# Hybrid encoder block: order of the value products and the probability turns on TensorE in band attention

## The chip, the cores and the metric

One NeuronCore of one Trainium2 chip runs the whole block in one program. The metric is the device time of one execution in microseconds (us), here the median of three runs.

## The reference

The input is x of 1024 tokens by 1024 channels, float32. The block is RMS-norm, one combined input projection, two groups of heads, one output projection with a residual, then RMS-norm, a SwiGLU feed-forward layer (2816 hidden columns) and a second residual. One head group is a gated DeltaNet of four heads of 128. The other, which the change is about, is band attention with 8 heads of 64:

```
q, k = rms_norm per head;  chunks of 64 tokens; a chunk sees itself and the 8 chunks before it
scores = einsum('bcqhd,bckhd->bchqk', qc, kb) * Dh**-0.5
scores = where(valid, scores + bias[rel position clipped to +-128], -1e30)
p      = softmax(scores);   out = einsum('bchqk,bckhd->bcqhd', p, vb)
```

## The kernel before

The kernel is written engine by engine: each engine has one hand-written queue that it works off in order, and semaphores are the only tie between them. Stages follow each other: input norm and projections up to some 371 us, attention to some 481 us, DeltaNet, output projection, feed-forward.

**How attention is tiled.** A unit v is a pair of heads and a tile of 128 queries; there are NV = 32, eight for each of four pairs (`unit_of`, line 386). The query tiles of a pair come in the order 0, 7, 1, 6, 2, 5, 3, 4 (`TILE_ORDER`). With at most five key tiles of 128 per query tile, the even units of a pair have 1, 2, 3 and 4 key tiles and the odd ones 5. Each unit goes through these steps, for its two heads s = 0 and 1:

- `att_scores` (line 1676, TensorE, matmuls at L1684): q times k of each key tile into PSUM. It waits until the unit before has had its bias, since all units use the same PSUM banks.
- bias, mask and row maximum (VectorE, L1546), from PSUM into SX, which has room for UNITS = 3 units. It waits for the scores and for the turn of the unit three before.
- exponential with row sum (ScalarE, L821), then the reciprocal of both heads' sums (VectorE, L1560).
- scaling by the reciprocal (GpSimd, L731), in place in SX, one instruction per head.
- `att_turn` (line 1689, TensorE, L1699 and for a fifth key tile L1704): transposes of the probabilities into PSUM. Head 0 waits for its scaling and for VectorE's copy of the unit before; head 1 for its scaling and ScalarE's copy of the unit before; the fifth tiles for ScalarE's copy of the unit before's fifth tiles.
- copies of the turned tiles from PSUM to PT, which is double-buffered by unit: head 0 by VectorE (L1551), head 1 by ScalarE (L1070), the fifth tiles of both heads by ScalarE (L1073).
- `att_pv` (line 1707, TensorE, L1716): V times the turned probabilities, two heads side by side in one bank. It waits for all of the unit's copies and for the copy of the product before it.
- the product's copy to PROJ (VectorE, L1556).

**What sets the order.** TensorE's order is the loop at line 2004: in iteration v the scores of unit v+2, the turn of unit v, the product of unit v-1. VectorE's loop (line 1532) is, in iteration v: bias of v for both heads, copy of the turned head 0 of v-2, copy of the product of v-3, reciprocal of v. ScalarE's (line 1063): both exponentials of v, then its copies of v-2. GpSimd's (line 728) scales unit after unit. The waits of these steps, in short:

```
att_turn:  scaled >= 2v+s+1;  s=0: pt0 >= v;  s=1: pt1 >= copied_count(v-1, 1);  fifth tiles: pt1 >= copied_count(v, 0)
att_pv(v): pt0 >= v+1;  pt1 >= copied_count(v+1, 0);  ao >= v + AO0
```

SP's queue holds the bias loads, all issued as attention starts, and two units of output weights that wait until the 16th tile of scores has its bias (line 528). After the loop TensorE waits for the last copies and starts the DeltaNet stage (line 2012 on); ScalarE, VectorE and GpSimd wait there for the last copy of a product (`ao`; lines 1075, 1562 and 605).

Of the kernel before, what the change touches and what calls it, by code (L numbers as in the profile page):

```python
# [112 lines left out]
def ge(eng, sem, value):  # L113

    if isinstance(value, int) and value <= 0:
        return
    eng.wait_ge(sem, value)
# [19 lines left out]
def hymba_block(nc, x, units, gain_mix, gain_q, gain_k, bias_rev, gain_att, conv_w, a_log, dt_bias,  # L137
                gain_dn, gain_ffn, w_gate, w_up, w_down, bias_ext, bias_rows, kept, hidden, down_t, out):
    with ExitStack() as ctx:
# [60 lines left out]
        with ExitStack() as stack:  # L200
# [6 lines left out]
            [("pad_s", [P, 2, 2, 4, HALF], F32), ("UVD", [P, 2, 4, HALF], F32)])  # L207
        ctx.enter_context(nc.sbuf_tensor("region1", [P, 2 * KT * T], F32))
        _, BIAS, SX, PT = att
        DG, DB, KS, EX, DD, BR, PP, WT, VNEW, OSQ, ORS, STATE, NL, KB, VBD, IN, QD, KD, UT, TT = dna  # L210
        WO = outs[0]
# [174 lines left out]
        def unit_of(v):  # L386
            qb = TILE_ORDER[v % NT]
            nt = min(qb + 1, BAND)
            return v // NT, qb, nt, qb + 1 - nt
# [7 lines left out]
        def main(v):  # L397
            return min(unit_of(v)[2], 4)

        def tail(v):  # L400
            return unit_of(v)[2] > 4

        def turned_cols(v, s):
            return slice((16 + 4 * s) * P, (16 + 4 * s + main(v)) * P)
# [4 lines left out]
        def copied_count(v, part):  # L409
            return v + sum(map(tail, range(v))) + part  # L410

        def sx(v, s):
            return SX[:, 2 * (v % UNITS) + s, 0:unit_of(v)[2] * P]
# [8 lines left out]
        def turned(v, first, n):  # L422
            return PT[:, v % 2, first * P:(first + n) * P]
# [46 lines left out]
        with nc.Block() as block:  # L470
# [1205 lines left out]
            def att_scores(pe, v):  # L1676

                pair, qb, nt, kb0 = unit_of(v)
                ge(pe, A["biased"], 2 * v)
                for j in range(nt):  # L1680
                    for s in range(2):
                        first = score_cols(v, s).start + j * P
                        rows = slice(s * DHA, (s + 1) * DHA)
                        mm = pe.matmul(ps_cols[:, first:first + P], PROJ[rows, Q0 + pair, qb * P:(qb + 1) * P],  # L1684
                                       PROJ[rows, K0 + pair, (kb0 + j) * P:(kb0 + j + 1) * P], start=True, stop=True)
                        if j == nt - 1:
                            mm.then_inc(A["scores"], 1)

            def att_turn(pe, v):
                for s in range(2):  # L1690
                    pe.wait_ge(A["scaled"], 2 * v + s + 1)
                    if v >= 1:
                        if s == 0:
                            pe.wait_ge(A["pt0"], v)
                        else:
                            pe.wait_ge(A["pt1"], copied_count(v - 1, 1))
                    for j in range(main(v)):
                        first = turned_cols(v, s).start + j * P
                        mm = pe.transpose(ps_cols[:, first:first + P], sx(v, s)[:, j * P:(j + 1) * P], ident[:, :])  # L1699
                    mm.then_inc(A["turned"], 1)  # L1700
                if tail(v):
                    ge(pe, A["pt1"], copied_count(v, 0))
                    for s in range(2):
                        mm = pe.transpose(ps_cols[:, (24 + s) * P:(25 + s) * P], sx(v, s)[:, 4 * P:5 * P], ident[:, :])  # L1704
                    mm.then_inc(A["turned"], 1)

            def att_pv(pe, v):

                pair, qb, nt, kb0 = unit_of(v)
                pe.wait_ge(A["pt0"], v + 1)  # L1710
                pe.wait_ge(A["pt1"], copied_count(v + 1, 0))
                pe.wait_ge(A["ao"], v + AO0)
                for j in range(nt):
                    for s in range(2):
                        first = (kb0 + j) * P + s * DHA
                        mm = pe.matmul(ps_cols[s * DHA:(s + 1) * DHA, PV_COLS], PROJ[:, V0 + pair, first:first + DHA],  # L1716
                                       turned(v, 4 * s + j if j < 4 else 8 + s, 1), start=(j == 0), stop=(j == nt - 1))
                mm.then_inc(A["pv"], 1)
# [234 lines left out]
            def _(pe):  # L1953
# [50 lines left out]
                for v in range(NV):  # L2004
                    if v + 2 < NV:
                        att_scores(pe, v + 2)
                    att_turn(pe, v)
                    if v >= 1:
                        att_pv(pe, v - 1)
                att_pv(pe, NV - 1)  # L2010

                pe.wait_ge(A["biased"], 2 * NV)
# [107 lines left out]
```

## Time and profile before

| what | us |
|---|---|
| median of three runs (lowest to highest) | 1481.87 (1481.31 to 1483.17) |
| the profiled execution: its time, its span | 1482.93, 1481.2 |
| TensorE matmuls busy, weight loads busy | 1394.6 (94%), 1168.5 (79%) |
| GpSimd, VectorE, ScalarE busy | 793.5 (54%), 755.5 (51%), 588.5 (40%) |
| attention: first scores to last product | 371.5 to 481.3 |

Busy shares of the whole span average over stages. A row of a timeline gives start and length in us, engine, source line, operation and the tiles written and read; in square brackets how long the engine had been idle before and what it waited for. PE is TensorE, PEld its weight loads, DVE VectorE, ACT ScalarE, POOL GpSimd. Matmuls are pipelined and a group's end is modelled, so the busy time of a group reaches a little into the next. A granted clock of 1.00 is 2.4 GHz, 0.50 is 1.2 GHz.

### The profile page before, as it was taken

What the parts mean: (1) busy time and instruction counts of PE and PEld (TensorE: products, weight loads), DVE (VectorE), ACT (ScalarE), POOL (GpSimd) and SP (SyncE); (2) the same over time, 40 slices, a digit from 0 to 9 for tenths busy, and PEclk for the clock granted to TensorE, in tenths of its full rate; (3) what the DMA queues carried; (4) which work ended last, traced back from release to release, by engine and by line L of the source; (5) the groups of instructions that cost most, each with busy time, mean ns of one, the idle gap of its engine ahead of it and who ended that gap; (6) DMA issues with size and microseconds to landing.
All of it is one profiled execution on the core that took longest, in us unless ns stands there. A gap on an engine that the chain in (4) does not pass through costs nothing.

```text
span 1481.2 us, 20626 instructions
## 1 busy us (share of the span) xinstructions
PE 1394.6 (94%) x7678; PEld 1168.5 (79%) x7678; DVE 755.5 (51%) x1142; ACT 588.5 (40%) x956; POOL 793.5 (54%) x582
## 2 busy tenths in 40 slices
PE   5999999999899789999998679999999999899999
PEld 5888888888777578888887568888888888688887
DVE  5322145540575476768436565555555555434652
ACT  5455257720565243334223323333333333354441
POOL 6233322221898635633403468888778877455542
PEclk9999999999899899999999899999999999999999
DMA  5311111110200001002122024444444444786664
GB/s 186 115 42 42 43 45 46 52 43 19 83 2 2 0 12 61 0 0 100 43 100 74 26 78 171 164 163 164 163 164 164 163 163 164 246 303 225 195 192 154
DMA packets 45321, 154.52 MB, mean 104 GB/s; under 512 B 5800, under 2 KB 5808, under 8 KB 38200
## 3 DMA queue, kind: packets, MB, share of 16 engines
q1 hardware_dynamic: 43888, 149.74, 28.7%
q10 hardware_dynamic: 1352, 3.70, 0.7%
q8 instruction: 51, 0.84, 0.2%
q14 instruction: 30, 0.25, 0.1%
HBM read 113.29 MB, written 42.75 MB: 105 GB/s over the span
## 4 chain that ended last, share of the span: by engine, by line
PE 80%; DVE 7%; POOL 4%; ACT 4%; issue 3%; DMA 1%; ACTq 0%; DVEq 0%; SPq 0%; POOLq 0%
PE ps L1907 24%; PE ps L335 19%; PE ps L1932 14%; PE ps L346 5%; PE ps L1816 2%; PE ps L1684 2%; PE ps L1858 2%; POOL SX L731 2%; PE ps L1716 1%; PE ps L1852 1%; DVE TT L1283 1%; PE ps L1699 1%; PE ps L322 1%; PE ps L1739 1%; PE ps L1665 1%
## 5 line engine op out<-in xcount | busy, mean ns | idle before, releaser
L335 PE MATMUL ps<-HT,SPLIT 128*128 128x512 f32 (+1 forms) x1488 | 325.6, 378 | 0.3 <-POOL SPLIT L287 0.3
L335 PEld LDWEIGHTS ps<-HT,SPLIT 128*128 128x128 f32 x1488 | 267.6, 190 | 50.9 <-POOL SPLIT L287 0.4
L1932 PE MATMUL ps<-S,HI 128*128 128x512 f32 x616 | 191.6, 392 | 5.8 <-DVE LO L1417 5.8
L780 POOL TENSOR_TENSOR S<-RAB,S 128x512 fp32r<-128x512 f32 x77 | 105.8, 1376 | 102.1 <-ACT S L967 101.6
L285 POOL CAST SPLIT<-RAW 128x1024 fp32r<-128x1024 f32 x31 | 32.8, 1059 | 230.5 <-PE ps L335 125.4
L1932 PEld LDWEIGHTS ps<-S,HI 128*128 128x128 f32 x616 | 116.7, 190 | 30.5 <-issue 6.2
L1907 PE MATMUL ps<-S,WR 128*128 128x512 f32 x528 | 125.7, 394 | 9.1 <-POOL WR L633 6.7
L1907 PEld LDWEIGHTS ps<-S,WR 128*128 128x128 f32 x528 | 100.7, 191 | 31.1 <-POOL WR L633 7.1
L1907 PE MATMUL ps<-HI,WR 128*128 128x512 f32 x352 | 113.6, 393 | 8.1 <-DVE LO L1306 8.1
L1932 PE MATMUL ps<-S,LO 128*128 128x512 f32 x308 | 120.6, 392 | 0.0
L1907 PE MATMUL ps<-HI,WX 128*128 128x512 f32 x352 | 115.7, 390 | 3.9 <-POOL WX L633 3.1
L1417 DVE TENSOR_TENSOR LO<-RAB,HI 128x512 fp32r<-128x512 f32 x77 | 61.6, 809 | 103.6 <-ACT HI L964 103.6
L633 POOL TENSOR_TENSOR WR<-RAWG,WR 128x512 fp32r<-128x512 f32 x44 | 64.4, 1473 | 67.3 <-ACT WR L922 67.3
L731 POOL TENSOR_SCALAR SX<-SX,row_inv 128x640 f32<-128x640 f32 (+4 forms) x64 | 93.9, 1486 | 9.0 <-DVE row_inv L1560 8.9
L964 ACT ACTIVATE HI<-RAB 128x512 fp32r<-128x512 f32 x77 | 48.7, 633 | 114.7 <-PE ps L1932 65.6
L1907 PEld LDWEIGHTS ps<-HI,WR 128*128 128x128 f32 x352 | 66.9, 190 | 22.4 <-POOL WR L633 8.5
L1907 PEld LDWEIGHTS ps<-HI,WX 128*128 128x128 f32 x352 | 66.1, 188 | 18.7 <-POOL WX L633 5.1
L287 POOL TENSOR_TENSOR SPLIT<-RAW,SPLIT 128x1024 fp32r<-128x1024 f32 x31 | 75.2, 2426 | 2.5
L633 POOL TENSOR_TENSOR WX<-RAWU,WX 128x512 fp32r<-128x512 f32 x33 | 43.2, 1324 | 59.1 <-ACT WX L922 59.1
L1907 PE MATMUL ps<-S,WX 128*128 128x512 f32 x264 | 66.0, 400 | 5.0 <-POOL WX L633 5.0
L1907 PE MATMUL ps<-LO,WR 128*128 128x512 f32 x176 | 69.1, 392 | 0.0
L1907 PE MATMUL ps<-LO,WX 128*128 128x512 f32 x176 | 68.5, 389 | 0.0
(269 smaller groups left out, 2802.6 us busy)
## 6 DMA issues: line engine op xcount, KB each, us to landing
hidden<-HB SPq DMA_DIRECT2D x11, 1792.0 KB, 6.7
RAB<-hidden SPq DMA_DIRECT2D x77, 256.0 KB, 3.2
RAW<-units SPq DMA_DIRECT2D x37, 512.0 KB, 3.6
RAWG<-w_gate SPq DMA_DIRECT2D x11, 1024.0 KB, 10.8
RAWU<-w_up SPq DMA_DIRECT2D x11, 1024.0 KB, 4.9
RAWD<-w_down SPq DMA_DIRECT2D x11, 1024.0 KB, 8.8
down_t<-RAWD SPq DMA_DIRECT2D x11, 1024.0 KB, 3.8
RAB<-down_t SPq DMA_DIRECT2D x44, 256.0 KB, 3.6
```

The source lines that it names most:

```text
L285: pool.tensor_copy(dst[:, 0, :], RAW[:, slot, :]).then_inc(hi_done, 1)
L287: pool.tensor_tensor(dst[:, 1, :], RAW[:, slot, :], dst[:, 0, :].bitcast(F32), ALU.subtract).then_inc(split_done, 1)
L335: mm = pe.matmul(ps[:, bank + a // HALF, a % HALF:a % HALF + width], w, right[other][:, k, a:a + width], start=(k == 0 and part == 0 and o ...
L346: mm = pe.matmul(ps[:, bank + dh, :], left(part), unit[:, other, dh * HALF:(dh + 1) * HALF], start=(first and part == 0 and other == 0), s ...
L633: pool.tensor_tensor(weights(n)[:, 1, :], raw_block(u, RAW_AT[i]), weights(n)[:, 0, :].bitcast(F32), ALU.subtract).then_inc(F["lo"], 1)
L731: pool.tensor_scalar(sx(v, s), sx(v, s), stat(row_inv, v, s), None, ALU.mult).then_inc(A["scaled"], 1)
L780: pool.tensor_tensor(down_b(q, 1), RAB[:, q % RAWS, 1, :], down_b(q, 0).bitcast(F32), ALU.subtract).then_inc(R["b_lo"], 1)
L964: act.activation(down_a(q, 0), RAB[:, q % RAWS, 0, :], ACT.Copy).then_inc(R["hi"], 1)
L1417: dve.tensor_tensor(down_a(q, 1), RAB[:, q % RAWS, 0, :], down_a(q, 0).bitcast(F32), ALU.subtract).then_inc(R["a_lo"], 1)
L1684: mm = pe.matmul(ps_cols[:, first:first + P], PROJ[rows, Q0 + pair, qb * P:(qb + 1) * P], PROJ[rows, K0 + pair, (kb0 + j) * P:(kb0 + j + 1 ...
L1907: mm = pe.matmul(ps[:, bank, :], weights(n)[:, part, k * P:(k + 1) * P], left_block(i, other, k), start=(i in (1, 5, 6, 7) and k == 0 and ...
L1932: mm = pe.matmul(ps[:, bank + t, :], down_a(q, part)[:, t * P:(t + 1) * P], down_b(q, other), start=(p == 0 and i in (1, 6, 5, 7) and part ...
```

## The change

In iteration v of TensorE's loop over attention's units the product of unit v-1 is issued before the turn of unit v, where it was issued after it. The first iteration has no product, and the last product, after the loop, is unchanged. Every instruction keeps its own waits.

```diff
                 for v in range(NV):
                     if v + 2 < NV:
                         att_scores(pe, v + 2)
-                    att_turn(pe, v)
                     if v >= 1:
                         att_pv(pe, v - 1)
+                    att_turn(pe, v)
                 att_pv(pe, NV - 1)
```

## Rows read from the trace of the kernel before

**Rows 1.** The page, the chain that ended last, by engine.

```profile
PE 80%; DVE 7%; POOL 4%; ACT 4%; issue 3%; DMA 1%; ACTq 0%; DVEq 0%; SPq 0%; POOLq 0%
```

**Rows 2.** Windows over attention and after: us, busy time of each engine, clock, DMA.

```profile
371.00:381.40 10.40, 7.17 (x55) 5.87 (x56) 3.79 (x17) 5.47 (x15) 8.34 (x9) 0.61 0.54 191
423.00:448.50 25.50, 24.86 (x301) 20.14 (x301) 17.30 (x60) 16.12 (x45) 23.60 (x18) 1.00 0.01 2
487.30:497.60 10.30, 5.21 (x19) 4.07 (x20) 2.23 (x4) 2.32 (x7) 9.27 (x10) 0.60 0.01 2
```

**Rows 3.** Timeline, one cycle of large units, TensorE: start, us, instructions, idle before.

```profile
424.94 1.39 PE L1684 MATMUL ps<-PROJ 64*128 64x128 f32 x20
...
426.25 1.24 PE L1699 MATMUL ps<-ident,SX 128*128 128x128 f32 x8
...
427.64 1.09 PE L1716 MATMUL ps<-PT,PROJ 128*64 128x128 f32 x16
...
428.66 0.72 PE L1684 MATMUL ps<-PROJ 64*128 64x128 f32 x8
...
429.31 0.57 PE L1699 MATMUL ps<-ident,SX 128*128 128x128 f32 x2
...
429.81 1.31 PE L1716 MATMUL ps<-PT,PROJ 128*64 128x128 f32 x20
```

**Rows 4.** Timeline of GpSimd alone, attention's second half.

```profile
429.25 5.55 POOL L731 TENSOR_SCALAR SX<-SX,row_inv 128x640 f32<-128x640 f32 x4 [1.30 <-DVE row_inv L1560]
435.36 17.95 POOL L731 TENSOR_SCALAR SX<-SX,row_inv 128x640 f32<-128x640 f32 x12 [0.56 <-DVE row_inv L1560]
...
460.73 16.79 POOL L731 TENSOR_SCALAR SX<-SX,row_inv 128x640 f32<-128x640 f32 x10 [0.56 <-DVE row_inv L1560]
```

**Rows 5.** Timeline, all engines, from the scores of unit 19 on.

```profile
432.37 1.34 PE L1699 MATMUL ps<-ident,SX 128*128 128x128 f32 x8
432.46 0.82 DVE L1546 CUSTOM_DVE_ANT_0 SX<-ps,BIAS 128x640 f32<-128x640 f32 x1 [0.93 <-PE ps L1684]
...
433.33 0.83 ACT L821 ACTIVATE SX<-SX,neg_max 128x640 f32<-128x640 f32 x1 [2.21 <-DVE neg_max L1546]
...
434.98 0.57 ACT L1070 ACTIVATE PT<-ps 128x512 f32<-128x512 f32 x1
...
435.10 0.17 DVE L1560 RECIPROCAL row_inv<-row_sum 128x2 f32<-128x2 f32 x1 [0.26 <-ACT SX L821]
...
435.45 0.37 ACT L1073 ACTIVATE PT<-ps 128x256 f32<-128x256 f32 x1
...
435.69 0.41 PE L1699 MATMUL ps<-ident,SX 128*128 128x128 f32 x2 [0.17 <-ACT PT L1070]
```

**Rows 6.** Timeline of TensorE alone, single groups from the whole of attention.

```profile
384.71 0.66 PE L1699 MATMUL ps<-ident,SX 128*128 128x128 f32 x4
...
386.54 1.39 PE L1684 MATMUL ps<-PROJ 64*128 64x128 f32 x20
...
399.57 1.39 PE L1684 MATMUL ps<-PROJ 64*128 64x128 f32 x20
...
433.85 0.44 PE L1716 MATMUL ps<-PT,PROJ 128*64 128x128 f32 x4
...
441.65 0.88 PE L1699 MATMUL ps<-ident,SX 128*128 128x128 f32 x6
...
445.01 1.09 PE L1699 MATMUL ps<-ident,SX 128*128 128x128 f32 x8
...
469.06 1.39 PE L1684 MATMUL ps<-PROJ 64*128 64x128 f32 x20
...
477.57 0.66 PE L1699 MATMUL ps<-ident,SX 128*128 128x128 f32 x4 [1.21 <-POOL SX L731]
...
479.95 1.31 PE L1716 MATMUL ps<-PT,PROJ 128*64 128x128 f32 x20 [0.48 <-DVE PROJ L1556]
```

**Rows 7.** Who waited for whom in attention, in total.

```profile
DVE PROJ L1556 <- PE ps L1716: 15.9, 21, 2.4
```

## The prediction

> **What bounds the kernel now.** I read the page's chain first, then the windows over the attention stage, then its timeline, and last the waits. The chain that ended last is TensorE's for 80% [rows 1]. So what the edit does to TensorE's order inside attention counts, unless another engine paces that stage. The edit touches no other stage: it swaps two steps in a loop that runs from 371 to 481 us. The windows show two engines nearly full while a pair of heads is worked on: in 423.0 to 448.5 us TensorE is busy 24.86 of 25.50 us and GpSimd 23.60, VectorE and ScalarE 17.30 and 16.12, and TensorE's clock is at its upper level, 1.00 of 2.4 GHz [rows 2]. The eight units of a pair alternate: even ones have 1, 2, 3, 4 key tiles ("small"), odd ones always 5 ("large"). Below, S is a unit's scores, T the turn of its probabilities, V its product with V.
>
> The pace is best read as a cycle, from the scores of one large unit to those of the next. In the one that starts at 424.94 [rows 3] TensorE goes from phase to phase with scarcely a gap: S(17), T(15), V(14), S(18) from 428.66, T(16), V(15). A group's busy time is 0.07 us more than its distance to the next (V(14): 1.09 against 428.66-427.64=1.02), as matmuls overlap; I take that off below. So V(15) takes 1.24 and S(19) follows at 429.81+1.24=431.05, after 6.11 us. A pair has four such cycles, from 399.57 to 424.94 us [rows 3, 6]: **25.37 us**. GpSimd has gaps only twice a pair, 1.30 and 0.56 us [rows 4], and otherwise a full queue. Either engine could be called the bound, so I price the edit by following the dependencies.
>
> **The change, step by step.** No instruction is added or removed: in each iteration one V and one T change places, with the three waits of V and up to five of T. Neither issues a DMA, and no queue of SP or GpSimd is reordered. Two loads of output weights wait in SP's queue until the first pair's last scores have their bias; they start some 1 us later and are used after attention. I cost them at nothing: their cover is the 80 us of attention still to come.
>
> Before, in an even iteration v, TensorE does S(v+2), T(v), V(v-1). V(v-1) is a large unit's and needs all three copies of its turned probabilities, the last being ScalarE's copy of the fifth tile, the tail copy. T(v) doesn't need that one, only the first two and GpSimd's scaling, so it runs while ScalarE still makes the tail copy. **Now V(v-1) stands in front, and TensorE waits with T(v) queued behind it, and behind T(v) the scores S(v+3), which feed VectorE, ScalarE and GpSimd.** In odd iterations V is a small unit's, whose copies are long made; there the swap costs nothing, since the five-tile turn behind it has nobody waiting until VectorE's and ScalarE's next copies, which follow their own bias and exponentials.
>
> How late is the tail copy? One chain [rows 5]: S(19) ends and TensorE moves on at 432.37; VectorE's bias starts at 432.46, ScalarE's exponentials at 433.33, its copy of the second head at 434.98, the tail copy at 435.45, ending at 435.82. That is 3.45 us after S(19). The hand-over from ScalarE to TensorE is seen where a turn waited: the copy begun at 434.98 took 0.57, so it ended at 435.55, and the matmul began at 435.69: 0.14 us. Hence V(17) can start **3.60 us** after S(19) ends. A hand-over from GpSimd takes only 0.05 (its last scaling ends at 460.73+16.79=477.52 [rows 4], the matmul starts at 477.57 [rows 6]); with that the chain is 3.50, the lower bound, and with twice 0.14 it is 3.73, the upper. The releaser is ScalarE, so I take 3.60.
>
> What does TensorE do meanwhile in the new order? V(small), T(large), S(small). From rows 3: V(14) 1.02; T(15) 1.39, of which 0.15 is a pause in its eight turns (1.24 against 1.09 in row 445.01 [rows 6]), so 1.24; S(18) 0.65 (428.66 to 429.31). That is 2.91 us and leaves a wait of 0.69. With a V of one tile, 0.37 [rows 6], and an S of three, some 0.87 (between 0.65 for two and 1.32 for five), it is 2.48 and the wait 1.12. So there is a wait in every even iteration, and the cycle becomes the length of the chain:
>
> cycle = 3.60 (chain) + 1.24 (V large) + T(small) + 1.31 (S large, 424.94 to 426.25) = 6.15 + T(small).
>
> T(small), each row's busy time less 0.07 [rows 3, 6]: one tile 0.50, two 0.59, three 0.80, four 1.02 (eight turns). Cycles: 6.65, 6.74, 6.95, 7.17, sum 27.51 against 25.37, **+2.14 us a pair**. GpSimd stays out of it: a large unit's scaling starts 3.0 us after its scores (432.37 [rows 5] to 435.36 [rows 4]) and takes 3.7 (the 5.55 of a large and a two-tile unit less some 1.8), due at 6.7, while that unit's T now begins some 7.3 us after those scores.
>
> Sum over the stage. In the first pair V(1) hardly waits, because TensorE ran there at 0.61 of its clock (371.0 to 381.4 [rows 2]) and the copies keep up: 0.1. The two cycles from 386.54 to 399.57 [rows 6] take 13.03 and become 6.95+7.17=14.12: +1.09. From 399.57 to the last scores at 469.06 [rows 6] there are eleven cycles, 69.49 us; they become 2x27.51+6.65+6.74+6.95=75.36: +5.87. So the last scores are late by 7.06.
>
> The end: from those scores to the last V before is 479.95-469.06=10.89 [rows 6], with GpSimd's last scaling in the lead. After: S 1.31, chain 3.60, V(29) 1.24, T(30) 1.02, then a hand-over to ScalarE 0.10, its copy 0.57 and 0.14 back, V(30) 1.02, the eight turns of T(31) 1.02, hand-over 0.10, two copies 0.84 (434.98 to 435.82), 0.14: 11.10. V(30) now waits for copies of its own before T(31), where before it ran beneath the copies of T(31): +0.21. Total **+7.3 us**. The next stage starts when the last V is copied, so it moves one to one. The profiled execution took 1482.93 with a span of 1481.2; they become 1490.2 and 1488.5. The median of the runs shown is 1481.87, so **1489.2**.
>
> What goes the other way: V(v-1) is done earlier, and VectorE's wait for V, 15.9 us in 21 waits [rows 7], shrinks. It is worth nothing: the large units' reciprocals, which GpSimd waits for, are released by ScalarE's sum (the one at 435.10 [rows 5]) and not by V.
>
> By rows 2 GpSimd is the fuller engine beside TensorE's weight loads, 23.60 against 20.14 of 25.50 us. The Trainium skill's Perfetto Trace Analysis (Identifying the Most-Contended Engine) says to judge TensorE by its weight-load share, not its matmul share, and to take the engine of highest occupancy as the one to work on. By that rule TensorE has a fifth in hand, the swap disturbs nothing and the sum would be 0. I follow the dependencies, since the loss is made of waits, whichever engine is fuller.
>
> **Rivals.**
> *GpSimd paces the stage: no change.* Its gaps stay at 1.86 us a pair [rows 4] and TensorE's new waits come out of slack. For it: 17.95 us of scaling without a gap from 435.36. Against: TensorE's slack is 0.64 us a pair by rows 2, the new waits are 3.6. Time 1482.
>
> *Faster: V was the late one.* If the reciprocals of large units waited in VectorE's queue behind copies of V, an earlier V would close GpSimd's gaps, 1.86 us in three pairs: 5.6 us, 1476.3. It decides if copies of V end later than ScalarE's sums of large units. Against it is the row at 435.10.
>
> *Half the loss.* The tail copy comes sooner than in rows 5, and the waits take the place of pauses that go (0.17 at 435.69): +2.5 to +4.5, so 1485.4.
>
> *The clock falls.* TensorE would stand 0.7 to 1.1 us in each cycle. It ran at 0.60 in a stretch where it was busy 5.21 of 10.30 us, and at 1.00 where it was busy 24.86 of 25.50 [rows 2]; the new share, 24.9 of 27.5, is nearer the second. One stretch of 10 us at the lower level inside attention would do 5 us less work: 1494. The Trainium skill's TensorE: Matmul & The Clock Gate (A second HAM failure mode: psum-queue depth-cycling) reports a kernel whose small idle times between groups of matmuls made the clock swing; in the cycle of rows 3 it doesn't.
>
> **How the numbers follow.** Forecast 0.73, half the loss 0.10, no change 0.08, faster 0.05, clock 0.04. The forecast's own range: the chain's bounds take 1.3 off or add 1.7 over 13 cycles, and the stretches at the lower clock [rows 2] may fall otherwise, 2 us either way: 1486 to 1492. Reaching toward half the loss, I give 1484.8 to 1492.4. About 0.2% (3 us) is what a measurement of this kernel can tell from no change. Slower: the forecast, the clock and most of half the loss, 0.85; within: 0.10; faster: 0.05.
>
> **What would show it.** In the new profile: TensorE's line 1716 waiting for ScalarE's line 1073 some 14 times, 0.7 to 1.1 us each; a large unit's scores every 6.65 to 7.17 us; GpSimd with a gap in every cycle, about 4 us a pair; VectorE waiting for turns where it waited for V. I am wrong if those cycles stay at 6.1 to 6.6, or if the last scores aren't some 7 us late.

## The result and the profile after

The changed kernel takes 1489.37 us (median of six runs, 1487.30 to 1490.09), the kernel before 1482.47 on the same chip: a ratio of 1.0045 with a 95% interval of 1.0032 to 1.0058, that is 4.7 to 8.6 us more. The profiled execution has a span of 1488.4 us against 1481.2.

One cycle of large units in the new order, from the timeline of the changed kernel (all engines; start and length in us, engine, line):

```profile
427.47 1.39 PE L1684 MATMUL ps<-PROJ 64*128 64x128 f32 x20
...
428.79 1.09 PE L1716 MATMUL ps<-PT,PROJ 128*64 128x128 f32 x16
...
429.76 0.83 ACT L821 ACTIVATE SX<-SX,neg_max 128x640 f32<-128x640 f32 x1 [1.58 <-DVE neg_max L1546]
...
429.81 1.09 PE L1699 MATMUL ps<-ident,SX 128*128 128x128 f32 x8
...
431.06 0.71 PE L1684 MATMUL ps<-PROJ 64*128 64x128 f32 x8
...
431.39 0.57 ACT L1070 ACTIVATE PT<-ps 128x512 f32<-128x512 f32 x1
...
431.78 4.64 POOL L731 TENSOR_SCALAR SX<-SX,row_inv 128x640 f32<-128x640 f32 x3 [2.23 <-DVE row_inv L1560]
...
431.87 0.37 ACT L1073 ACTIVATE PT<-ps 128x256 f32<-128x256 f32 x1
...
432.34 1.31 PE L1716 MATMUL ps<-PT,PROJ 128*64 128x128 f32 x20 [0.57 <-issue]
...
433.58 0.44 PE L1699 MATMUL ps<-ident,SX 128*128 128x128 f32 x2
...
433.95 1.39 PE L1684 MATMUL ps<-PROJ 64*128 64x128 f32 x20
```

This answers to [rows 3, 5]. The product V(15), 20 matmuls at 432.34, starts 0.10 us after ScalarE's tail copy ends (431.87+0.37=432.24), and TensorE had stood still for 0.57 us by then. Its small turn T(16), which used to run at this point, follows at 433.58, and the next large scores at 433.95: the cycle is 6.48 us where it was 6.11. From the scores' end (428.79) to the product (432.34) is 3.55 us, the chain of the prediction. The row names no releaser ("issue"); that it is the tail copy is read here from the 0.10 us, and is tested below.

TensorE alone, groups from the whole stage, which answer to [rows 6]:

```profile
386.20 1.39 PE L1684 MATMUL ps<-PROJ 64*128 64x128 f32 x20
...
400.25 1.39 PE L1684 MATMUL ps<-PROJ 64*128 64x128 f32 x20
...
438.82 1.31 PE L1716 MATMUL ps<-PT,PROJ 128*64 128x128 f32 x20 [0.88 <-ACT PT L1073]
...
440.65 1.39 PE L1684 MATMUL ps<-PROJ 64*128 64x128 f32 x20
...
445.52 1.31 PE L1716 MATMUL ps<-PT,PROJ 128*64 128x128 f32 x20 [0.56 <-issue]
...
447.57 1.39 PE L1684 MATMUL ps<-PROJ 64*128 64x128 f32 x20
...
452.43 1.31 PE L1716 MATMUL ps<-PT,PROJ 128*64 128x128 f32 x20 [1.01 <-ACT PT L1073]
...
454.70 1.39 PE L1684 MATMUL ps<-PROJ 64*128 64x128 f32 x20
...
474.79 1.39 PE L1684 MATMUL ps<-PROJ 64*128 64x128 f32 x20
...
479.66 1.31 PE L1716 MATMUL ps<-PT,PROJ 128*64 128x128 f32 x20 [1.43 <-ACT PT L1073]
...
482.73 1.09 PE L1716 MATMUL ps<-PT,PROJ 128*64 128x128 f32 x16 [0.73 <-ACT PT L1070]
...
485.85 1.31 PE L1716 MATMUL ps<-PT,PROJ 128*64 128x128 f32 x20 [0.79 <-ACT PT L1073]
```

The brackets give TensorE's waits ahead of products. Scores of large units start at 427.47, 433.95, 440.65, 447.57 and 454.70: cycles of 6.48, 6.70, 6.92 and 7.13, **27.23 us** for the four where it was 25.37. The last three rows are the end of the stage: V(29), V(30) and V(31) each wait for copies.

Who waited for whom in attention, to be set beside [rows 7], and three windows (engines' busy us, granted clock):

```profile
DVE PT L1551 <- PE ps L1699: 23.0, 16, 2.6
...
PEld ps L1716 <- issue: 14.4, 15, 1.6
POOL SX L731 <- DVE row_inv L1560: 13.9, 12, 2.2
...
PE ps L1716 <- ACT PT L1073: 8.8, 9, 1.4
...
DVE PROJ L1556 <- PE ps L1716: 1.9, 1, 1.9
```

```profile
371.00:381.40 10.40, 7.01 (x60) 5.65 (x61) 4.12 (x17) 5.63 (x15) 8.62 (x9) 0.67 0.58 191
427.00:454.50 27.50, 24.42 (x305) 20.51 (x303) 17.36 (x59) 16.49 (x44) 23.73 (x17) 1.00 0.01 1
800.00:910.00 110.00, 83.66 (x349) 67.03 (x348) 69.27 (x63) 36.92 (x62) 67.42 (x42) 0.89 0.26 94
```

Of the waits ahead of products the profile puts 9, 8.8 us in all, down to the tail copy (L1073); the rest stand as "issue" or under another copy. VectorE's wait for products fell from 15.9 to 1.9 us and a wait for turns of 23.0 us stands in its place. GpSimd's waits for the reciprocals rose from 8.9 to 13.9 us. In the second window TensorE is busy 24.42 of 27.50 us with its clock at 1.00.

### The profile page after: what moved, and what is told of

Same layout as the page of the kernel before. It is cut to its first block, busy times and chain, and to the rows that moved or that the text cites. A ratio compares the mean times of both kernels' runs of the same rounds, so it can differ in the third digit from the quotient of the medians.

```text
span 1488.4 us, 20626 instructions
## 1 busy us (share of the span) xinstructions
PE 1391.6 (93%) x7678; PEld 1168.3 (78%) x7678; DVE 756.2 (51%) x1142; ACT 590.0 (40%) x956; POOL 793.8 (53%) x582
## 4 chain that ended last, share of the span: by engine, by line
PE 81%; DVE 7%; ACT 4%; issue 4%; POOL 2%; DMA 1%; ACTq 0%; DVEq 0%; SPq 0%; POOLq 0%
PE ps L1907 24%; PE ps L335 19%; PE ps L1932 14%; PE ps L346 5%; PE ps L1816 2%; PE ps L1684 2%; PE ps L1716 2%; PE ps L1858 2%; PE ps L1699 1%; PE ps L1852 1%; DVE TT L1283 1%; PE ps L322 1%; PE ps L1739 1%; PE ps L1665 1%; DMA RAWD<-w_down 1%
## 5 line engine op out<-in xcount | busy, mean ns | idle before, releaser
L731 POOL TENSOR_SCALAR SX<-SX,row_inv 128x640 f32<-128x640 f32 (+4 forms) x64 | 93.8, 1483 | 14.2 <-DVE row_inv L1560 13.9
L633 POOL TENSOR_TENSOR WR<-RAWU,WR 128x512 fp32r<-128x512 f32 x44 | 62.8, 1437 | 11.2 <-ACT WR L922 11.2
```

What stands on the lines that cost most here:

```text
L633: pool.tensor_tensor(weights(n)[:, 1, :], raw_block(u, RAW_AT[i]), weights(n)[:, 0, :].bitcast(F32), ALU.subtract).then_inc(F["lo"], 1)
L731: pool.tensor_scalar(sx(v, s), sx(v, s), stat(row_inv, v, s), None, ALU.mult).then_inc(A["scaled"], 1)
```

## The experiments

Two lengths are compared below. "Four cycles" is from the 9th to the 13th large scores, so from unit 17 to unit 25: 25.37 us before and 27.23 with the change. "Stage" is from the first scores to the start of the last product: 479.95-371.46=108.49 before and 485.85-371.63=114.22 with the change.

**Which iterations cost: the new order in even iterations only, and in odd ones only.**

```diff
-                    att_turn(pe, v)
-                    if v >= 1:
-                        att_pv(pe, v - 1)
+                    if v >= 1 and v % 2 == 0:      # 1 in the other kernel
+                        att_pv(pe, v - 1)
+                    att_turn(pe, v)
+                    if v >= 1 and not v % 2 == 0:
+                        att_pv(pe, v - 1)
```

> The product goes ahead of the turn in even iterations only (the product of a five-tile unit ahead of the turn of a small one). Theory: the whole loss sits there, a wait for ScalarE's tail copy, so the last scores start some 5.7 us later than before and the time is 1.003 to 1.006 of before, as for the full change. Rival (any iteration with the new order costs alike): half, about 1.002.

> The product goes ahead of the turn in odd iterations only (a small unit's product ahead of a five-tile turn). Theory: these copies are long made, so no wait arises; the pauses of 0.15 and 0.26 us in five-tile turns for GpSimd's scaling may be covered by the product, so -0.5 to -2 us, ratio 0.9985 to 1.000. Rival (any iteration with the new order costs alike): +3.6 us, 1.002.

Even only: ratio 1.0049 (1.0033 to 1.0064). Odd only: 0.9995 (0.9986 to 1.0004). TensorE's timeline with the new order in even iterations, single groups:

```profile
426.04 1.39 PE L1684 MATMUL ps<-PROJ 64*128 64x128 f32 x20
...
430.90 1.31 PE L1716 MATMUL ps<-PT,PROJ 128*64 128x128 f32 x20 [0.57 <-ACT PT L1073]
...
437.38 1.31 PE L1716 MATMUL ps<-PT,PROJ 128*64 128x128 f32 x20 [0.88 <-ACT PT L1073]
...
453.26 1.39 PE L1684 MATMUL ps<-PROJ 64*128 64x128 f32 x20
```

The four cycles take 453.26-426.04=27.22 us, the same as with the full change, with the same waits of 0.57 and 0.88. So the whole loss of a cycle sits in the even iterations, where a large unit's product stands ahead of a small turn. The stage is 113.38 us, 0.84 less than with the full change. Of this 0.56 lies at its end (483.84-473.34=10.50 us from the last large scores to the last product, for 11.06), since the last iteration is odd and V(30) runs beneath copies again; the rest lies ahead of unit 5, and has no cause that was tested.

With the new order in odd iterations only:

```profile
423.93 1.39 PE L1684 MATMUL ps<-PROJ 64*128 64x128 f32 x20
...
449.29 1.39 PE L1684 MATMUL ps<-PROJ 64*128 64x128 f32 x20
...
467.96 1.39 PE L1684 MATMUL ps<-PROJ 64*128 64x128 f32 x20
...
478.34 1.31 PE L1716 MATMUL ps<-PT,PROJ 128*64 128x128 f32 x20 [0.79 <-ACT PT L1073]
```

Four cycles take 449.29-423.93=25.36 us, as before. What I had expected to win from covered pauses was not there. The stage is 0.7 us shorter, and 0.5 of it lies at its end: 478.34-467.96=10.38 us from the last scores to the last product, 10.89 before. There V(31) had waited 0.48 us for VectorE's copy of V(30) [rows 6]; with V(30) ahead of the last turn it waits for the tail copy instead. The timing can't tell this from no change.

**Which instruction is waited for: the wait for the tail copy moved to the fifth key tile.** In `att_pv` of the full change:

```diff
-                pe.wait_ge(A["pt1"], copied_count(v + 1, 0))
+                pe.wait_ge(A["pt1"], copied_count(v, 1))
                 pe.wait_ge(A["ao"], v + AO0)
                 for j in range(nt):
+                    if j == 4:
+                        pe.wait_ge(A["pt1"], copied_count(v + 1, 0))
```

> The full change, but the product waits for the tail copy only ahead of its fifth key tile. Theory: the product of a large unit starts at the end of ScalarE's copy of the second head, 0.2 to 0.25 us earlier per cycle, some 14 cycles: 3 to 3.5 us less than the full change, so about +4 us to before, 1.002 to 1.0032, and the fifth tile never waits. Rival (TensorE waits for something else than ScalarE's copies, or GpSimd paces the stage): no difference from the full change, 1.0045.

Ratio 1.0015 (1.0004 to 1.0027). Timeline, ScalarE's two copies and TensorE's groups around them:

```profile
425.46 1.39 PE L1684 MATMUL ps<-PROJ 64*128 64x128 f32 x20
...
429.38 0.57 ACT L1070 ACTIVATE PT<-ps 128x512 f32<-128x512 f32 x1
...
429.86 0.37 ACT L1073 ACTIVATE PT<-ps 128x256 f32<-128x256 f32 x1
...
430.06 1.31 PE L1718 MATMUL ps<-PT,PROJ 128*64 128x128 f32 x20 [0.30 <-issue]
...
431.67 1.39 PE L1684 MATMUL ps<-PROJ 64*128 64x128 f32 x20
...
436.26 1.31 PE L1718 MATMUL ps<-PT,PROJ 128*64 128x128 f32 x20 [0.61 <-ACT PT L1070]
```

The product now starts 0.11 us after the first of the two copies ends (429.38+0.57=429.95) and no longer waits for the second; in the next cycle the profile names the first copy (L1070) where it named the tail copy. The cycle is 431.67-425.46=6.21 us instead of 6.48, four are 26.14 instead of 27.23, and the stage is 110.72 (114.72 with the full change after the same 10.2 us at the lower clock, see the table below). Removing 0.26 us from the chain removes 0.27 from a cycle. That is 4.0 us in the stage, more than expected (I had counted 14 cycles at 0.2 to 0.25), and the ratio of 1.0015 lies below the 1.002 to 1.0032 expected. It shows that ScalarE's copies are what TensorE waits for.

**A longer tail copy, in the new order and in the old.** The copy of 256 columns is made in four of 64:

```diff
-                            act.activation(turned(w, 8, 2), ps_cols[:, 24 * P:26 * P], ACT.Copy).then_inc(A["pt1"], 1)
+                            for q in range(4):
+                                mm = act.activation(PT[:, w % 2, 8 * P + q * 64:8 * P + (q + 1) * 64],
+                                                    ps_cols[:, 24 * P + q * 64:24 * P + (q + 1) * 64], ACT.Copy)
+                            mm.then_inc(A["pt1"], 1)
```

> The full change, with ScalarE's tail copy made in four instructions of 64 columns instead of one of 256. Estimate from its copies of 128 and 512 columns: 0.3 to 0.5 us longer. Theory: the cycle is the chain through this copy, so each of some 15 cycles grows by all of it: +4.5 to +7.5 us on top of the full change, ratio to before 1.0075 to 1.0095. Rival (GpSimd or TensorE's own work paces the cycle): under +1.5 us on top.

> The kernel before, with ScalarE's tail copy in four instructions of 64 columns. Theory: here the small unit's turn stands between the scores and the product and covers most of the copy, so the longer copy is paid in part: its 0.3 to 0.5 us less the margin. Rows of before give a margin of 0.1 us in cycles with one and two tiles and more in the others, so +2 to +5 us, less than the same edit costs in the new order. Rival (the copy is on the path in both orders alike): +4.5 to +7.5 us.

Ratios 1.0073 (1.0058 to 1.0089) and 1.0014 (1.0004 to 1.0024). The new order:

```profile
427.12 1.39 PE L1687 MATMUL ps<-PROJ 64*128 64x128 f32 x20
...
431.52 0.55 ACT L1074 ACTIVATE PT<-ps 128x64 f32<-128x64 f32 x4
...
432.17 1.31 PE L1719 MATMUL ps<-PT,PROJ 128*64 128x128 f32 x20 [0.75 <-issue]
...
455.07 1.39 PE L1687 MATMUL ps<-PROJ 64*128 64x128 f32 x20
```

and the old order:

```profile
424.29 1.39 PE L1687 MATMUL ps<-PROJ 64*128 64x128 f32 x20
...
449.91 1.39 PE L1687 MATMUL ps<-PROJ 64*128 64x128 f32 x20
```

The four pieces take 0.55 us where one took 0.37, so the edit is 0.18 us, less than the 0.3 to 0.5 I had estimated. Every cycle of the new order grew by it: four take 27.95 us, +0.72, and the stage 116.85, +2.63. In the old order the same edit makes four cycles 25.62, +0.25, and the stage 109.16, +0.67. So a cycle pays the longer copy in full in the new order (0.72/4=0.18) and about a third of it in the old one (0.25/4=0.06), where the small turn covers it. Both stages grew by less than was expected (+4.5 to +7.5 and +2 to +5 us), as the edit is smaller than the estimate that they were worked out from; the old order's time, 1483.90 us for 1481.75, is just inside.

**Is GpSimd the pace? It scales four of five key tiles.** The fifth tile's probabilities stay unscaled, so these two kernels leave out a part of the block. In both orders:

```diff
-                        pool.tensor_scalar(sx(v, s), sx(v, s), stat(row_inv, v, s), None, ALU.mult).then_inc(A["scaled"], 1)
+                        pool.tensor_scalar(sx(v, s)[:, 0:main(v) * P], sx(v, s)[:, 0:main(v) * P], stat(row_inv, v, s), None, ALU.mult).then_inc(A["scaled"], 1)
```

> The full change, with GpSimd scaling four of five key tiles (the fifth tile's probabilities stay unscaled: part of the computation is left out). GpSimd's work for a large unit falls by some 0.6 us, 2.5 us a pair. Theory: GpSimd is off the path in the new order, so 0 +- 0.5 us against the full change. Rival (GpSimd paces the stage): up to 2.5 us a pair less, 5 to 10 us faster than the full change.

> The kernel before, with GpSimd scaling four of five key tiles (the fifth tile's probabilities stay unscaled: part of the computation is left out). Theory: in the old order GpSimd and TensorE share the pace; TensorE's waits for scaled tiles (7.6 us in all, some 1 us a pair) go in part: -1 to -4 us. Rival (TensorE's order alone sets it): 0.

Ratios 1.0034 (1.0020 to 1.0048) and 0.9989 (0.9979 to 0.9999). The new order, the window over four cycles (its last number before the clock is GpSimd's busy time):

```profile
427.00:454.50 27.50, 24.43 (x305) 20.34 (x303) 17.50 (x59) 16.49 (x44) 21.21 (x17) 1.00 0.01 1
```

GpSimd is busy 21.21 instead of 23.73 us, and the four cycles take 27.22 us, as without the edit. In the old order they take 25.11, 0.26 less than before. The end of the stage, where the last turn had waited 1.21 us for GpSimd [rows 6], gets shorter too: 475.92-466.07=9.85 us for 10.89. So GpSimd had a small share in the old pace and has none that shows in the new one; that fells the rival by which it sets the pace.

**ScalarE's copies earlier.** In the new order ScalarE makes its copies of a five-tile unit between the two exponentials:

```diff
-                        for s in range(2):
-                            att_exp(act, v, s)
+                        att_exp(act, v, 0)
+                        if not mid:
+                            att_exp(act, v, 1)
...
+                    if mid:
+                        att_exp(act, v, 1)
```

with `mid` true where unit v-2 has five tiles and v is within range; the copies stand where the "..." is.

> The full change, with ScalarE making its copies of a five-tile unit between the two exponentials of the large unit two ahead instead of after both. Theory: the product of the large unit can start some 0.8 us earlier, so TensorE's wait in even iterations nearly goes; but the second exponential and the reciprocal come 0.75 us later, and GpSimd's scaling with them. Net against the full change -5 to -8 us, near or below before: ratio 0.998 to 1.001. Rival (the later reciprocal makes GpSimd the pace): no gain over the full change, 1.003 to 1.006.

Ratio 1.0026 (1.0016 to 1.0035), which lies between the two. Timeline:

```profile
425.58 1.09 PE L1720 MATMUL ps<-PT,PROJ 128*64 128x128 f32 x16
...
428.30 0.38 ACT L1075 ACTIVATE PT<-ps 128x256 f32<-128x256 f32 x1
...
428.77 1.31 PE L1720 MATMUL ps<-PT,PROJ 128*64 128x128 f32 x20
...
429.77 5.55 POOL L731 TENSOR_SCALAR SX<-SX,row_inv 128x640 f32<-128x640 f32 x4 [1.56 <-DVE row_inv L1564]
...
433.57 0.66 PE L1703 MATMUL ps<-ident,SX 128*128 128x128 f32 x4 [0.77 <-POOL SX L731]
```

The product at 428.77 waits for no more than 0.1 us after the tail copy (428.30+0.38), as planned. But the second half of the large turn, at 433.57, has now waited 0.77 us for GpSimd. Its scaling of that unit starts 4.19 us after the unit's scores (425.58 to 429.77), where it was 2.99 with the full change (428.79 to 431.78), since ScalarE's two copies now stand ahead of the second exponential. Four cycles take 26.20 us: about half of the loss came back, less than I had expected (a ratio of 0.998 to 1.001), and a wait for GpSimd took the place of the rest.

**Do the lengths repeat?** The kernels before and after, unchanged, once more:

> The kernel before, unchanged, for a second profile. Question: how far do a stage's lengths repeat? From the first scores to the start of the last product: 108.5 us as in the first profile if the lower-clock stretch at the start of attention lasts 10.2 us again, about 108.0 if it lasts 6.8 us. From there to the end of the span: anywhere in the 1001.0 to 1003.5 us that the nine other kernels show, not necessarily 1001.3. Rival (what follows attention is longer because of the change): the old order repeats 1001.3 and the new one 1002.5, each within 0.3.

> The full change, unchanged, for a second profile. From the first scores to the start of the last product 114.2 us with a lower-clock stretch of 6.8 us at its start, about 114.75 with one of 10.2 us; four cycles of large units 27.2 us in either. From there to the end of the span: 1001.0 to 1003.5. Rival (what follows attention is longer because of the change): 1002.5 within 0.3.

The second profile of the changed kernel, two windows, and below them the second window of the kernel before:

```profile
371.00:381.40 10.40, 7.63 (x60) 5.97 (x60) 4.47 (x19) 4.87 (x14) 8.40 (x9) 0.58 0.48 186
800.00:910.00 110.00, 82.77 (x335) 66.05 (x333) 66.95 (x62) 36.36 (x61) 67.11 (x42) 0.89 0.26 94
```

```profile
800.00:910.00 110.00, 83.89 (x344) 66.91 (x343) 67.97 (x61) 36.52 (x61) 65.21 (x43) 0.91 0.24 89
```

| kernel | lower clock at the start, us | stage, us | four cycles, us | from last product to end, us | clock, 800 to 910 us |
|---|---|---|---|---|---|
| before | 10.2 | 108.49 | 25.37 | 1001.27 | 0.91 |
| before, again | 10.2 | 108.47 | 25.36 | 1000.58 | 0.91 |
| changed | 6.8 | 114.22 | 27.23 | 1002.53 | 0.89 |
| changed, again | 10.2 | 114.72 | 27.23 | 1002.69 | 0.89 |
| tail in four, old order | 10.2 | 109.16 | 25.62 | 1003.19 | 0.89 |
| four of five tiles scaled, old order | 6.8 | 105.59 | 25.11 | 1003.47 | 0.88 |

The second column is how long the trace shows the lower level as attention began (before from 373.2 to 383.5 us, changed from 373.7 to 380.5, changed again from 372.7 to 382.9), the last column the granted clock's mean by the windows. With equal stretches at the lower clock the change costs 114.72-108.47=**6.25 us** in attention. The rest after attention is longer with the change in both pairs, by 1.3 and by 2.1 us, and goes with the clock that was granted at 800 to 910 us: over all thirteen profiles it is 1000.6 to 1001.7 us in the four with a mean of 0.91, and 1001.9 to 1003.5 in the nine with 0.88 or 0.89. The order alone doesn't fix it: two kernels with the old order have a rest of over 1003 us, and two with the product ahead in even iterations (even only, and copies earlier) have 0.91. That nothing of the 1.3 and 2.1 us comes from the change isn't shown.

**A try at a better version:** product ahead in odd iterations only, with the wait for the tail copy split as above.

> Product ahead of the turn in odd iterations only, and the wait for the tail copy moved to the product's fifth key tile: a try at a version better than both. Theory: the products of large units stand behind the small turns here and wait little, so at most 0.2 us in one or two cycles of four: 25.0 to 25.36 us per four cycles, ratio 0.998 to 1.000. Rival (the tail copy still sets the pace of the old order): 24.8 us or less per four cycles, ratio under 0.998.

Ratio 0.9996 (0.9987 to 1.0005), four cycles 25.35 us, as expected: the wait for the tail copy doesn't set the pace of these cycles. No version measured is faster than the kernel before by more than the timing can tell, among those that compute all of the block.

## Why the prediction was right, and where it was not

The time lay close to the forecast (1489.4 for 1489.2), but that is closer than its terms were, and in part luck: attention grew by 1 us less than the sum, and what follows attention came out longer. Point by point:

- *The place and the cause.* A large unit's product waits for ScalarE's tail copy in even iterations, with the small turn and the next large scores queued behind it. Shown by the odd/even pair (27.22 and 25.36), by the split wait and by the longer copy.
- *The wait per cycle.* Forecast 0.69 and up to 1.12 us, some 3.6 for four cycles; measured 0.57, 0.88, 0.56 and 1.01 us, 3.02 together. It said that line 1073 would show as the releaser some 14 times; the profile names it for 9 products and gives "issue" for 7.
- *The cycle.* Forecast 3.60 + 1.24 + T(small) + 1.31. The chain was 3.55, because the hand-over from ScalarE is 0.10 and not the 0.14 of the one row I took it from. T of one tile was **mis-sized**: 0.37 (433.58 to 433.95), not 0.50, as the row of 0.57 held a pause (the same two matmuls take 0.44 at 433.58). Four cycles were forecast at +2.14 and came out at +1.86, and the eleven cycles at +5.87 and came out at (474.79-400.25)-69.49=+5.05.
- *The end of the stage.* From the last large scores to the last product 11.10 us forecast, 485.85-474.79=11.06 measured, including the two copies that V(30) now waits for.
- *The start.* Forecast +0.1 to unit 5's scores. In the first profile they came 0.5 us sooner (386.20-371.63=14.57 for 15.08), where the lower clock lasted 6.8 us instead of 10.2; in the second, with 10.2, it was 15.07. That V(1) would hardly wait held in the second profile; in the first it waited 0.88 us for the tail copy.
- *The sum.* +7.3 in attention against 6.25 measured at equal clocks: 0.8 too much from the eleven cycles, the rest from the start and the two cycles after it. That the next stages move one to one isn't what the profiles show: the spans of the first pair differ by 7.2 us, with 5.73 in attention at unequal clocks and 1.3 behind it. The timing, 4.7 to 8.6 us, holds the forecast and the 6.25 alike and can't tell them apart.
- *Moved work costs nothing in odd iterations.* Right for the cycles (25.36 for 25.37). GpSimd's margin was thinner than the forecast's 0.6 us, though: the large turn T(17) began 6.85 us after its scores (428.79 to 435.64) and not 7.3, with its scaling due at 6.7 by the forecast's count.
- *An earlier product helps nobody.* Right in the cycles: with the small units' products earlier and nothing else, four take 25.36 us. Not quite at the stage's end, where V(31) had waited for the copy of V(30), and the odd iterations alone gained 0.5 us.
- *The rivals.* GpSimd doesn't pace the new order (27.22 us with 2.5 us less work). The rule of the Trainium skill's Perfetto Trace Analysis (Identifying the Most-Contended Engine), by which GpSimd is the engine to work on, doesn't lead to this result: TensorE, with a fifth of its weight-load time in hand, waited 3.02 us ahead of products in four cycles, which grew by 1.86. The clock didn't fall inside the stage: 1.00 in the window with TensorE busy 24.42 of 27.50 us. With waits of 0.56 to 1.01 us per cycle, the swings that the Trainium skill's TensorE: Matmul & The Clock Gate (A second HAM failure mode: psum-queue depth-cycling) reports for one kernel aren't seen here. Half the loss, +2.5 to +4.5 us, is outside the 6.25 of the profiles and the 4.7 to 8.6 of the timing.

## What to carry to other kernels

On an in-order engine a step that isn't needed yet is cover for the wait of the step behind it: before two steps are swapped, write down when each one's last input arrives, and put first the one whose input arrives first. What the swap costs is read from a cycle: add up the chain of steps that leads to the late input, row by row, and compare its length with the work that is left to fill it. An earlier finish is worth something only if somebody on the path waits for it, and a wait total such as 15.9 us doesn't tell that.

## What the runs showed of the hardware

I hadn't expected the granted clock to differ so much between profiles of stages that the edits don't touch: between 800 and 910 us its mean was 0.88 to 0.91, and the rest after attention 1000.6 to 1003.5 us over all kernels. The edits of attention only shift when the stages behind it start. Whether that shift decides the clock there, or chance, wasn't settled: the unchanged kernel had 0.91 twice and the full change 0.89 twice, and two are few. A hand-over from ScalarE to TensorE took 0.10 us at 432.34 and 0.11 with the split wait.
